# Two dependent products, interleaved bank by bank or issued one after the other

## The chip, the cores and the metric

One Trainium2 chip, all 8 cores, one program on each, with no exchange between them. The time is the device time of the slowest core in microseconds. Each core has TensorE (PE) for matmuls, VectorE (DVE), ScalarE (ACT), GpSimd (POOL) and SyncE (SP), which issues the DMAs. Each engine works through its own instructions in the order of the program and waits on semaphores.

## The reference

The kernel computes one inference step of a two-layer trunk with model width 1024 and hidden width 4096, for 16384 prompt rows, 16 meta rows ahead of them, and 32 sample streams of 64 rows.

```
x = x + pool_mixer(rmsnorm(x))                    # windows 2, 4, 8, 16; 4 groups of 256 x 256 weights
x = x + relu(rmsnorm(x) @ w_up[0])**2 @ w_down[0] # 1024 -> 4096 -> 1024
b, c, v = split(rmsnorm(x) @ w_conv_in)           # 1024 -> 3 x 1024
u = c * v;  y = sum_k conv_w[k] * u[row - 2 + k]  # causal, width 3
x = x + (b * y) @ w_conv_out
x = x + relu(rmsnorm(x) @ w_up[1])**2 @ w_down[1]
return rmsnorm(x), and the last rows of both mixers' states
```

## The kernel before

Each core holds 2048 prompt rows and 256 sample rows as 18 tiles of 128 rows, and a halo tile of which 2 rows matter. The residual X stays in SBUF in f32 for the whole program. The normalised rows lie transposed in hT, bf16. The rows are worked on in five groups: the sample group (tiles 16 and 17, and the halo in layer 0) and four groups of four tiles, 512 columns wide.

The weights come in 20 chunks (`CHUNKS`): eight chunks of 512 hidden columns for the first MLP, four of 256 channels for the convolution mixer, eight for the second MLP. Two buffers W hold two chunks. A chunk is loaded in eight pieces: SP moves one into a stage buffer, POOL casts it to bf16 into W (lines 906 to 919).

An **iteration** (`ITS`) is one chunk with one group of rows; there are 104. In an MLP chunk its first product is four steps "up": each fills one PSUM bank with 8 matmuls (line 571), ACT takes relu into r (line 675), DVE multiplies bank and r into aT (line 786). Its second product is the steps "down", one for each tile and half of the columns, so eight for a full group: each fills a bank with 4 matmuls out of aT (line 582), and DVE adds the bank to X (line 793). In a convolution chunk the first product is two steps "cin" with three banks each, v, u and b, of 8 matmuls (line 596). Behind each stands a chain: ACT copies v (L691), DVE multiplies to u (L810), ACT and DVE form the three taps (L700, L815, L818), ACT keeps the last columns of u (L711, or L706 in the sample group), which waits for DVE's L818, and DVE multiplies with the third bank into gT (L823). The second product is the steps "cout", a bank of 2 matmuls each (line 607), and the same add into X.

For the half iterations of the very last chunk the groups are pairs of tiles, 256 columns wide.

The order of all this is written out once, by `plan()`, as one list of steps, `seq`. All engines walk that list, so each engine has its own work in this order. `rounds()` deals out the product steps: in round `it` it takes the first product of iteration `it` (list a) and the second product of iteration `it - 1` (list b), and `merged(a, b)` places the b steps evenly behind the a steps: up, down, down, up, down, down and so on, or cin, four couts, cin, four couts. `emit()` puts a step into the list and then calls `background()`, which counts slots, one for each product step, and at certain slots adds a piece of the weights, a norm (ACT statistics L633 to L640, then POOL writes hb, L873) or a turn (PE transposes hb, L560, DVE copies it to hT, L774). A norm is taken from its queue at even slots, its turn comes at least 5 slots later. At the start, `plan()` runs the pooling mixer tile by tile, in ticks, with 3 to 6 product steps at the end of each tick.

PSUM's eight banks are handed out in turn over the whole list: the k-th filling waits until filling k - 8 has been read (`wait_bank`). The semaphores of DVE and ACT count banks emptied in the order of the list.

Of the kernel before, what the change touches and what calls it, by code (L numbers as in the profile page):

```python
# [39 lines left out]
def tiles_of(it):  # L40

    ci, g = ITS[it]
    kind, l, q = CHUNKS[ci]
    return GRP[g] + ([HALO] if g == SAMPLE and kind == "mlp" and l == 0 else [])
# [19 lines left out]
def first_half(it):  # L64

    if CHUNKS[ITS[it][0]][0] == "mlp":
        return [("up", it, fb) for fb in range(4)]
    return [("cin", it, jj) for jj in range(2)]


def second_half(it):
    kind = "down" if CHUNKS[ITS[it][0]][0] == "mlp" else "cout"
    return [(kind, it, t, dh) for t in tiles_of(it) for dh in range(2)]


def merged(a, b):

    if not a:
        return list(b)
    out = []  # L80
    for k, step in enumerate(a):
        out.append(step)
        out += b[k * len(b) // len(a):(k + 1) * len(b) // len(a)]
    return out


def plan():
# [60 lines left out]
    def done_first(it):  # L148

        ci = ITS[it][0]  # L150
        if ci + 2 < len(CHUNKS) and all(j <= it for j, e in enumerate(ITS) if e[0] == ci):
            gap = 2 if ci == 0 else 5
            loads.extend([count["slot"] + gap * k, (ci + 2, k)] for k in range(4))

    def done_second(it):
        ci, g = ITS[it]
        kind, l, q = CHUNKS[ci]
        if ci + 2 < len(CHUNKS) and all(j <= it for j, e in enumerate(ITS) if e[0] == ci):
            gap = 2 if ci == 0 else 5
            at = max([count["slot"]] + [e[0] + gap for e in loads])  # L160
            loads.extend([at + gap * k, (ci + 2, 4 + k)] for k in range(4))
        if kind == "mlp" and l == 0 and q == 7:
            to_norm.extend((t, 2) for t in tiles_of(it))
        elif kind == "mlp" and q == 7:
            seq.extend(("final", t) for t in GRP[g])
        elif kind == "conv" and q == 3:
            if g == 3:
                seq.append(("conv_state_out",))
            to_norm.extend((t, 3) for t in GRP[g])

    def rounds():

        for it in range(len(ITS) + 1):
            a = first_half(it) if it < len(ITS) else []
            b = second_half(it - 1) if it else []
            for step in merged(a, b):
                yield step
            if it < len(ITS):
                done_first(it)
            if it:  # L180
                done_second(it - 1)

    def ready(step):
        return all(e in turned for e in needs(step[1]))

    work = rounds()
    ahead = [next(work)]

# [933 lines left out]
```

## Time and profile before

| | us |
|---|---|
| median of 3 runs | 1442.26 |
| lowest and highest | 1441.11, 1588.29 |
| profiled execution | 1442.33 |
| its span, slowest core | 1440.1 |
| spans of the eight cores | 1431.5 to 1440.1 |

The profile is one execution on the slowest core. Times in it count from the first instruction of that core. In a view by groups of instructions, idle time is that of the engine just before them and is put down to what ended it. In the timeline a row gives the start, the time, the engine and line, the operation, output and inputs, and in brackets the idle time before it. A matmul's time there holds its way through the array, so the pace of PE is read from the start of one group to the start of the next. A wait for several semaphores is put down to the one that came last.

### The profile page before, as it was taken

To read this page: it belongs to the slowest core of one execution; us is meant where nothing else is said; L and a number is where in the kernel's file an instruction comes from. 1 tells how busy PE (TensorE), PEld (TensorE's weight loads), DVE (VectorE), ACT (ScalarE), POOL (GpSimd) and SP (SyncE) were. 2 spreads that over 40 slices of the span, in tenths; PEclk is the share of its full clock that TensorE was granted. 3 is DMA by queue.
4 is the path that set the end of the run, shared out by engine and by line. 5 is a ranking of instruction groups with operands and counts; after the bars stand their busy time and mean duration, and the time that the engine had idled before them with its cause. 6 is when DMAs were issued, how large, how long until landed. Compare 5 with 4: busy or idle time off the path is not lost.

```text
span 1440.1 us, 24250 instructions; the slowest of 8 cores (1431.5 to 1440.1 us)
## 1 busy us (share of the span) xinstructions
PE 1336.1 (93%) x7216; PEld 672.1 (47%) x7216; DVE 866.2 (60%) x1399; ACT 394.4 (27%) x867; POOL 308.4 (21%) x382
## 2 busy tenths in 40 slices
PE   0257999999999999999999999899999999999997
PEld 0134554444444444455454454444444444444464
DVE  0245775555556555556877777855555555555576
ACT  1244541111111111254222223531111111111155
POOL 4231111302011120243241212422021120202023
PEclk9977999999999999999999999999999999999999
DMA  8432011503031130211230310133030221302024
GB/s 235 151 117 89 1 33 59 176 1 117 15 103 59 59 94 25 74 60 45 74 118 22 97 60 30 46 103 109 9 118 26 92 74 44 117 1 88 1 104 161
DMA packets 48297, 108.37 MB, mean 75 GB/s; under 512 B 3833, under 2 KB 17273, under 8 KB 48178
## 3 DMA queue, kind: packets, MB, share of 16 engines
q1 hardware_dynamic: 48178, 106.84, 23.7%
q8 instruction: 68, 1.11, 0.3%
q14 instruction: 51, 0.42, 0.1%
HBM read 97.04 MB, written 9.79 MB: 74 GB/s over the span
## 4 chain that ended last, share of the span: by engine, by line
PE 88%; DMA 3%; DVE 3%; ACT 2%; POOL 2%; issue 2%; SPq 0%; DVEq 0%; ACTq 0%; POOLq 0%
PE ps L582 35%; PE ps L571 35%; PE ps L596 12%; PE ps L607 4%; PE ps L560 2%; DMA stage<-w_up 1%; ACT junk L633 1%; DMA psbb<-psb 1%; DMA stage<-w_down 1%; PE ps L548 1%; DMA npool<-h0f 1%; POOL W L906 1%; POOL hb L873 0%; DVE X L770 0%; DVE X L793 0%
## 5 line engine op out<-in xcount | busy, mean ns | idle before, releaser
L582 PE MATMUL ps<-W,aT 128*128 128x512 bf16 x2368 | 566.5, 379 | 1.9 <-DVE aT L786 1.4
L571 PE MATMUL ps<-hT,W 128*128 128x512 bf16 (+2 forms) x2688 | 557.3, 350 | 1.7 <-DVE hT L774 1.7
L793 DVE TENSOR_TENSOR X<-ps,X 128x512 f32<-128x512 f32 (+1 forms) x736 | 477.9, 683 | 9.4 <-PE ps L582 9.2
L786 DVE TENSOR_TENSOR aT<-ps,r 128x512 bf16<-128x512 f32 (+2 forms) x336 | 206.6, 615 | 407.5 <-ACT r L675 404.3
L675 ACT ACTIVATE r<-ps 128x512 f32<-128x512 f32 (+2 forms) x336 | 179.9, 538 | 739.1 <-PE ps L571 705.0
L571 PEld LDWEIGHTS ps<-hT,W 128*128 128x128 bf16 x2688 | 261.9, 98 | 257.5 <-issue 5.4
L582 PEld LDWEIGHTS ps<-W,aT 128*128 128x128 bf16 x2368 | 229.3, 97 | 262.8 <-issue 5.3
L906 POOL TENSOR_SCALAR W<-stage,gcolsb 128x512 bf16<-128x512 f32 x128 | 88.4, 705 | 537.1 <-PE ps L571 437.4
L596 PE MATMUL ps<-hT,W 128*128 128x512 bf16 (+2 forms) x960 | 195.0, 359 | 2.5 <-DVE gT L823 2.4
L596 PEld LDWEIGHTS ps<-hT,W 128*128 128x128 bf16 x960 | 92.8, 97 | 99.1 <-issue 6.4
L873 POOL TENSOR_SCALAR hb<-X,rs 128x1024 bf16<-128x1024 f32 (+1 forms) x56 | 62.5, 1117 | 244.5 <-ACT rs L640 229.3
L633 ACT ACTIVATE junk<-X 128x1024 bf16<-128x1024 f32 (+2 forms) x93 | 97.7, 1050 | 54.1 <-DVE X L770 44.7
L909 POOL TENSOR_SCALAR W<-stage 128x1024 bf16<-128x1024 f32 x64 | 66.8, 1049 | 104.5 <-DMA stage<-w_down 57.3
L915 POOL TENSOR_SCALAR W<-stage,gcolsb 128x256 bf16<-128x256 f32 x96 | 49.2, 531 | 119.4 <-PE ps L596 57.7
L607 PE MATMUL ps<-W,gT 128*128 128x512 bf16 x288 | 70.6, 379 | 0.0
L560 PE MATMUL ps<-identb,hb 128*128 128x128 bf16 x448 | 35.4, 224 | 26.1 <-POOL hb L873 25.2
L521 PE MATMUL ps<-bandsb,h 128*128 128x128 bf16 x16 | 3.5, 308 | 56.6 <-ACT h L655 31.1
L815 DVE SCALAR_TENSOR_TENSOR yb<-u,cwb,yb 128x512 f32<-128x512 f32 (+1 forms) x40 | 29.2, 730 | 38.2 <-ACT yb L700 38.2
L700 ACT ACTIVATE yb<-u,cwb 128x512 f32<-128x512 f32 (+1 forms) x40 | 27.3, 681 | 82.4 <-DVE u L810 82.4
L560 PEld LDWEIGHTS ps<-identb,hb 128*128 128x128 bf16 x448 | 29.6, 100 | 39.1 <-issue 31.9
L607 PEld LDWEIGHTS ps<-W,gT 128*128 128x128 bf16 x288 | 27.2, 97 | 29.3 <-issue 1.9
L774 DVE COPY hT<-ps 128x1024 bf16<-128x1024 bf16 (+1 forms) x56 | 37.1, 663 | 5.6 <-PE ps L560 5.6
(57 smaller groups left out, 414.9 us busy)
## 6 DMA issues: line engine op xcount, KB each, us to landing
stage<-w_up SPq DMA_DIRECT2D x64, 512.0 KB, 4.4
stage<-w_down SPq DMA_DIRECT2D x64, 512.0 KB, 3.9
stage<-w_cin SPq DMA_DIRECT2D x24, 512.0 KB, 4.3
X<-xin SPq DMA_DIRECT2D x18, 512.0 KB, 9.6
y<-yo SPq DMA_DIRECT2D x18, 512.0 KB, 2.7
stage<-w_cout SPq DMA_DIRECT2D x8, 512.0 KB, 3.7
wpf<-w_pool SPq DMA_DIRECT2D x1, 1024.0 KB, 11.7
bandsb<-bands SPq DMA_DIRECT2D x1, 546.0 KB, 8.3
```

Source lines behind the costliest of these rows:

```text
L560: mm = e.transpose(out=to[:, d, 0:128], in_=hb[b][:, d * 128:(d + 1) * 128], identity=ident)
L571: mm = e.matmul(bank(kp)[:, 0:n], w_up_of(ci % 2)[:, d, fb * 128:(fb + 1) * 128], hT[:, d, c0:c0 + n], start=d == 0, stop=d == 7)
L582: mm = e.matmul(bank(kp), aT[it % 2][:, fb, off:off + 128], w_down_of(ci % 2)[:, fb, dh * 512:(dh + 1) * 512], start=fb == 0, stop=fb == 3)
L596: mm = e.matmul(bank(kp + x)[:, 0:n], w_cin_of(ci % 2)[:, sec, d, jj * 128:(jj + 1) * 128], hT[:, d, c0:c0 + n], start=d == 0, stop=d == 7)
L607: mm = e.matmul(bank(kp), gT[it % 2][:, jj, off:off + 128], w_cout_of(ci % 2)[:, jj, dh * 512:(dh + 1) * 512], start=jj == 0, stop=jj == 1)
L633: e.activation(out=junk[0:rows, :], in_=X[0:rows, t, :], func=AF.Square, accum_out=ss[0:rows, col:col + 1]).then_inc(act_st, 1)
L675: e.activation(out=r_sb[kr % 2][:, 0:n], in_=bank(kp)[:, 0:n], func=AF.Relu).then_inc(act_relu, 1)
L786: e.tensor_tensor(out=aT[it % 2][:, fb, 0:n], in0=bank(kp)[:, 0:n], in1=r_sb[kr % 2][:, 0:n], op=ALU.mult).then_inc(dve_ps, 1)
L793: e.tensor_tensor(out=x, in0=bank(kp)[0:R, :], in1=x, op=ALU.add).then_inc(dve_ps, 1)
L873: e.tensor_scalar(out=hb[b][0:R, :], in0=X[0:R, t, :], scalar1=rs[0:R, col:col + 1], scalar2=1.0, op0=ALU.mult, op1=ALU.mult).then_inc(poo ...
L906: op = e.tensor_scalar(out=w_up_of(ci % 2)[:, 2 * piece + a, :], in0=st[:, a * 512:(a + 1) * 512], scalar1=gcols[:, c:c + 1], scalar2=1.0, ...
L909: op = e.tensor_scalar(out=w_down_of(ci % 2)[:, piece - 4, :], in0=st, scalar1=1.0, scalar2=1.0, op0=ALU.mult, op1=ALU.mult)
```

## The change

`merged` is removed. In each round all steps of the first product of iteration `it` come first, and behind them all steps of the second product of iteration `it - 1`.

```diff
-def merged(a, b):
-
-    if not a:
-        return list(b)
-    out = []
-    for k, step in enumerate(a):
-        out.append(step)
-        out += b[k * len(b) // len(a):(k + 1) * len(b) // len(a)]
-    return out
-
-
 def plan():
...
         for it in range(len(ITS) + 1):
             a = first_half(it) if it < len(ITS) else []
             b = second_half(it - 1) if it else []
-            for step in merged(a, b):
+            for step in a + b:
                 yield step
             if it < len(ITS):
                 done_first(it)
```

## Rows read from the trace of the kernel before

**Rows 1.** The page, section 1: busy us, share of the span, instructions.
```profile
PE 1336.1 (93%) x7216; PEld 672.1 (47%) x7216; DVE 866.2 (60%) x1399; ACT 394.4 (27%) x867; POOL 308.4 (21%) x382
```

**Rows 2.** Windows: us; busy PE, PEld, DVE, ACT, POOL; clock, DMA share, GB/s.
```profile
119.60:240.00 120.40, 117.73 (x788) 63.73 (x789) 82.81 (x134) 53.12 (x119) 15.60 (x16) 0.98 0.05 15
240.00:640.00 400.00, 400.00 (x1991) 191.06 (x1989) 227.63 (x367) 79.41 (x152) 75.47 (x101) 1.00 0.25 75
723.90:785.90 62.00, 62.00 (x313) 30.06 (x311) 47.80 (x79) 14.18 (x34) 14.68 (x27) 1.00 0.23 69
870.00:933.00 63.00, 58.10 (x361) 29.82 (x359) 48.73 (x78) 31.80 (x79) 23.65 (x24) 0.97 0.14 43
960.00:1391.40 431.40, 431.19 (x2157) 209.23 (x2156) 246.35 (x399) 84.03 (x161) 60.92 (x74) 1.00 0.20 61
```

**Rows 3.** Timeline of PE in an MLP chunk: start, us, line, [idle before].
```profile
406.07 1.89 PE L571 MATMUL ps<-hT,W 128*128 128x512 bf16 x8
407.80 1.89 PE L582 MATMUL ps<-W,aT 128*128 128x512 bf16 x8
409.52 1.89 PE L571 MATMUL ps<-hT,W 128*128 128x512 bf16 x8
```

**Rows 4.** Timeline of a full convolution iteration, from one first cin to the next.
```profile
703.24 5.34 PE L596 MATMUL ps<-hT,W 128*128 128x512 bf16 x24
...
704.83 2.47 DVE L793 TENSOR_TENSOR X<-ps,X 128x512 f32<-128x512 f32 x4
...
707.22 0.68 DVE L810 TENSOR_TENSOR u<-ps,v_sb 128x512 f32<-128x512 f32 x1
...
708.42 1.89 PE L607 MATMUL ps<-W,gT 128*128 128x512 bf16 x8
...
710.58 0.19 ACT L711 COPY u<-u 128x2 f32<-128x2 f32 x1 [1.87 <-DVE yb L818]
710.60 0.69 DVE L823 TENSOR_TENSOR gT<-ps,yb 128x512 bf16<-128x512 f32 x1
...
717.05 5.34 PE L596 MATMUL ps<-hT,W 128*128 128x512 bf16 x24
```

**Rows 5.** Timeline of the sample group's convolution iteration.
```profile
723.96 2.80 PE L596 MATMUL ps<-hT,W 128*128 128x258 bf16 x24
...
727.38 0.42 DVE L810 TENSOR_TENSOR u<-ps,v_sb 128x256 f32<-128x256 f32 x1
...
729.87 0.38 ACT L691 COPY v_sb<-ps 128x258 f32<-128x258 f32 x1
730.09 2.48 DVE L793 TENSOR_TENSOR X<-ps,X 128x512 f32<-128x512 f32 x4
```

**Rows 6.** Timeline of two norms in the last convolution chunk.
```profile
877.00 1.05 ACT L633 ACTIVATE junk<-X 128x1024 bf16<-128x1024 f32 x1
...
879.00 1.12 POOL L873 TENSOR_SCALAR hb<-X,rs 128x1024 bf16<-128x1024 f32 x1 [21.36 <-ACT rs L640]
...
880.50 0.59 ACT L691 COPY v_sb<-ps 128x512 f32<-128x512 f32 x1
...
881.25 0.69 DVE L810 TENSOR_TENSOR u<-ps,v_sb 128x512 f32<-128x512 f32 x1 [1.25 <-ACT v_sb L691]
```

**Rows 7.** Timeline of PE: the longest wait of that stretch.
```profile
903.59 6.86 PE L596 MATMUL ps<-hT,W 128*128 128x512 bf16 x24 [2.40 <-DVE gT L823]
```

**Rows 8.** Timeline of the first convolution iteration, behind an MLP iteration.
```profile
654.46 2.81 PE L596 MATMUL ps<-hT,W 128*128 128x258 bf16 x24
...
656.72 0.41 DVE L810 TENSOR_TENSOR u<-ps,v_sb 128x256 f32<-128x256 f32 x1
...
659.07 0.19 ACT L706 COPY u<-u 128x2 f32<-128x2 f32 x1 [1.24 <-DVE yb L818]
```

**Rows 9.** Timeline of DVE in a tick of the pooling mixer.
```profile
137.37 0.75 DVE L740 TENSOR_SCALAR h<-X,rs 128x1024 bf16<-128x1024 f32 x1 [0.71 <-ACT rs L640]
```

**Rows 10.** Timeline of PE at the end: the last output banks.
```profile
1426.93 3.61 PE L582 MATMUL ps<-W,aT 128*128 128x512 bf16 x16 [0.54 <-DVE aT L786]
```

## The prediction

> **What bounds the kernel now.** The profiled execution took 1442.33 us, span 1440.1 with 2.2 around it; the median of the three runs is 1442.26, so a sum made against the profile also stands for the median. I read first the busy shares: TensorE (PE) is busy for 93% of the span, VectorE (DVE) for 60% [rows 1]. Then the busy time by stretch [rows 2]: from 240 to 640 us and from 960 to 1391 PE is busy to within 0.2 us of the whole, at full clock. From 119.6 to 240 it is idle for 2.7 us in all, and in the convolution chunk at 723.9 to 785.9 for none. Only from 870 to 933, where the last convolution chunk runs beside norms and turns, is it idle for 4.9 us with the clock at 0.97. So there is hardly any waiting for a new order to take away: 4.9 + 2.7 us, some clock, and half a microsecond before the last four output banks [rows 10]. The question is whether plain order makes new waits.
>
> **What moves.** A step's place in the plan is counted in slots, and `background` hangs pieces, turns and norms on the slot number, not on the kind of step. Both orders begin an iteration with a step of the first product, which is the only one whose readiness counts, and both give it the same number of steps. So every norm, turn, piece and final keeps its slot, SP issues the same DMAs in the same order, and no instruction is added or lost; only product steps change places inside an iteration. DVE and ACT follow the same new order. One thing moves on POOL: the weights of chunk c+2 wait for the last "up" of chunk c, which now ends about 5 us earlier (twelve banks of 13.8 us, the last "up" done after 6.9 instead of 12.1). The transfers start earlier; PE waits for none of them before, so this is costed at nothing, and covered by PE being full [rows 2].
>
> **MLP iterations.** Eight matmuls of an "up" bank take 1.73 us, two "down" banks also 1.73 [rows 3]. In plain order PE spends 6.9 us on four "up" banks and 6.9 on eight "down" banks. DVE adds four banks in 2.47 us [rows 4], so 0.62 each against the 0.865 that PE needs for one: DVE keeps up even in the run of eight, and PSUM's eight banks are never all full. Cost zero. What hides it is 0.25 us per bank; without that, a run of eight would lag by 2 us at most, still inside eight banks.
>
> **Convolution iterations.** A full one takes 13.8 us of PE (703.24 to 717.05) [rows 4]: two "cin" of 5.18 and eight "cout" banks of 0.43. Here DVE needs 0.62 for an add of which PE makes one in 0.43, and the adds stand behind the chain of the second "cin". Put T at the end of that "cin" (708.42). gT starts at T+2.2 and its bank is free at T+2.9. Plain order puts eight "cout" banks behind it; the eighth needs that very bank and PE comes to it at 7 x 0.43 = T+3.0. It fits, by 0.1 us. The eight adds end at about T+7.6; the next "cin" needs DVE for its u at T+3.46+3.46+0.4 = T+7.3. Late by 0.3, and taken up by slack in the second chain. I take zero for full iterations.
>
> The Trainium skill, page "Perfetto Trace Analysis", section "Optimization Strategy", says that regimes bound by different engines may gain from being interleaved, which speaks against this change. The rows agree that the two products press on different engines in the convolution (0.43 on PE, 0.62 on DVE). If nothing buffered it, that rule would make the sum 16 x 8 x (0.62 - 0.43) = 24 us longer; by the bank count it is not.
>
> **The sample iteration behind a full one** (chunks q = 1, 2, 3) is different. Its two "cin" take PE only 2.6 us each. Before, its first chain starts at 727.38 and DVE is free again at 730.09, 2.7 us, and the second v copy starts on ACT at 729.87, 2.5 us after the first u [rows 5]; four adds hid that. In plain order DVE comes at T+7.6, frees at T+10.3, the second u can start at 10.75 (v copy 0.38 and the small copy behind it), its gT ends at T+13.5. PE has by then put out both "cin" (T+8.7) and seven "cout", and wants the eighth bank at T+11.75. It stands for 1.8 us, and the next "cin" for 0.2 more on the first add. 3 x 2.0 = **+6.0 us**. Bounds: 0 (if DVE comes early) and 3 each.
>
> **Norms and turns in the last convolution chunk.** ACT takes 3.1 us from a norm's start (877.00) until POOL has hb (879.00 + 1.12) [rows 6]. In each iteration a norm sits at slot 0 and one at slot 2, and a turn at slot 7 uses the latter. Before, slot 2 was ahead of the second "cin", so that norm went ahead of the second v copy, and the turn had 5 us of "cin" as cover. Now slot 2 is behind the second "cin": ACT first does v, yb and the copy L711 of that "cin", which waits for DVE. The first norm still delays the v copy. Behind two norms it began 3.5 us after the first (877.00, 880.50), and u 0.75 later (881.25) [rows 6]; behind one, u comes about 0.75 later than PE would allow. So L711 comes at u+3.4 [rows 4] = T+2.8, and hb is ready at T+6.0. PE reaches the turn after six "cout" and one turn, T+3.2, and waits 2.8 us. This happens in the iterations of groups 0 and 1 (2 x 2.8). In the second a third norm, behind a weight cast of about 1 us on POOL, makes its turn wait 0.9 more. For group 3 and the first "up" iteration with norms 8 to 11 packed between four short "up" banks I add 0.7 and 2.6. Sum 9.8, in place of the 4.9 idle before, of which 2.4 were a wait for gT [rows 7] that the new order does not have: **+4.9**. Bounds: -3 and +10.
>
> Clock: behind the 2.40 us wait 24 matmuls took 6.86 us where others of that form take 5.34 [rows 4, 7], so one drop from 2.4 towards 1.2 GHz costs 1.5. Two such waits in place of one: **+1.5** (0 to 4).
>
> The first convolution iteration has the same pattern with a "down" phase behind it: its turn at slot 7 wants the norm of slot 2. Its "cin" starts at 654.46, u at 656.72 and the copy L706, which waits for DVE, at 659.07: 2.35 after u and 4.6 after the start [rows 8]. With norm 8 behind it (1.75, half of the 3.5 that two took [rows 6]), the second v copy and the small one, the second u starts 7.2 after the start, its L706 at 9.6 and the norm at 9.7; hb is there at 12.8. PE reaches the turn after 5.3 for both "cin", 5.2 for six "down" banks and about 0.5 for a turn, at 11.0: **+1.8** (0 to 3).
>
> **Start-up**, 120 to 240 us. Ticks of the pooling mixer take 3, 5 or 6 steps; these now come as three "up" in one and five "down" in the next. The next tick's statistics stand on ACT behind the last relu, and DVE waits for them (0.71 before [rows 9]). DVE is busy 69% there [rows 2]. I take **+1** (-2 to +5). **Tail**: the last "up" bank comes earlier, the 0.54 us wait goes [rows 10], **-0.5** (-1 to 0).
>
> Sum: 6.0 + 4.9 + 1.5 + 1.8 + 1.0 - 0.5 = +14.7, so 1442.3 + 14.7 = **1457 us**, +1.0%.
>
> **Rivals.** (a) The chance of the forecast, stalls at those named places, is 0.68; its own range is 1447 to 1467. (b) Buffers hide it: the sample stall is absent (ACT and DVE a little earlier than I count), and the norm region only trades one wait for another or loses its 4.9 and 1.5. Best case 1442.3 - 4.9 - 1.5 - 1 - 0.5 = 1434, typical 1440. For it: the 2.4 us wait for gT is really caused by norms placed ahead of the second v copy. Against: the turn then loses its cover. Chance 0.17. (c) Start-up costs more: PE is idle 2.7 us there now, and with DVE delayed by ACT in every second tick of twelve, 1.5 each gives +9 on top, 1466. Chance 0.08. (d) Slower by over 2%: the eighth "cout" bank. My margin in full iterations is 0.1 us. If gT ends 1 us later than I count, each of 16 runs of eight stands 0.9 us and, with the clock falling behind each for 0.5 to 1.5, gives 16 x 1.9 = 30, with the rest 1487. It decides from the point at which gT is free later than T+3.0. Against: that chain starts 0.4 us behind PE's bank of u and nothing stands ahead of it [rows 4]. Chance 0.07.
>
> To (d) belongs a page of the Trainium skill, "TensorE: Matmul & The Clock Gate", section "A second HAM failure mode: psum-queue depth-cycling": small pauses between groups of matmuls that cycle through the banks can make the clock swing and cost throughput between bursts. No row here shows that: where PE cycled through all banks in this trace the clock was 1.00 [rows 2].
>
> That the diff does nothing isn't open: the order is what it edits.
>
> **Numbers.** A measurement of this kernel tells about 2% (29 us) from no change. Within 2% lie (a), (b), (c): 0.92. Slower: (d) 0.07. Faster: only 8 us of waits exist in the stretches touched, so 0.01. The range runs from 1438, inside (b), to 1474, above (c) and the upper bounds of the two large terms.
>
> **What would show it.** In the trace after: PE at 400.0 of 400 in the first MLP stretch (if not, the count for MLP is wrong); three waits of "cout" L607 for gT L823 of about 2 us; turns L560 waiting for hb L873 for about 3 us twice between 870 and 930; no wait of L596 for gT; DVE waiting less for relu in MLP; POOL's W casts released about 5 us earlier. Waits of L607 in every convolution iteration would be (d); none at all (b).

## The result, and the profile after

The changed kernel is slower: by the runs of both kernels the ratio is 1.0177, with a 95% interval of 1.0133 to 1.0221. That it is slower is clear of noise; whether by less or more than 2% is not. Its profiled execution took 1467.13 us against 1442.33. Two runs of each kernel stand behind the ratio, 1467.13 and 1467.29 against 1441.11 and 1442.26; the two others of each, up to 1678 us, are left out, as the cores of one die showed a lower clock in them. The forecast was 1457.

The first section of the page of the changed kernel:

```profile
PE 1339.9 (91%) x7216; PEld 670.8 (46%) x7216; DVE 896.3 (61%) x1399; ACT 393.0 (27%) x867; POOL 307.5 (21%) x382
```

Against [rows 1] PE's work is the same, 7216 matmuls, and its share fell from 93% to 91%. The windows of the slowest core show where (columns as in [rows 2]):

```profile
119.70:240.00 120.30, 114.37 (x767) 61.29 (x768) 81.13 (x131) 52.53 (x120) 16.11 (x16) 0.98 0.05 15
240.00:640.00 400.00, 400.00 (x1979) 190.76 (x1978) 239.53 (x366) 79.48 (x152) 75.29 (x101) 1.00 0.24 75
...
870.00:956.00 86.00, 73.76 (x422) 36.32 (x421) 60.02 (x98) 35.33 (x87) 23.62 (x24) 0.96 0.12 38
960.00:1391.40 431.40, 431.40 (x2135) 205.87 (x2134) 257.08 (x392) 81.95 (x153) 67.24 (x82) 1.00 0.21 65
```

The two long MLP stretches are full of matmuls as before [rows 2]. PE is idle for 5.9 us in the start-up window, against 2.7, and for 12.2 us around the last convolution chunk, where it was idle for 4.9. These windows do not hold quite the same work in both kernels; the next table compares like with like.

Since both orders give every round the same matmuls, the starts of the rounds can be laid side by side. A **round** `it` is what the prediction calls an iteration: the first product of `it` with the second of `it - 1`. The table goes from the start of a round's first product to the start of a later one, median of the six cores with a complete record; it is worked out from the matmuls of the traces, so its numbers stand in no single view. Medians do not add up exactly; on the two profiled slowest cores the whole is 24.8.

| stretch | before | after | more |
|---|---|---|---|
| start-up, rounds 1 to 6 | 103.7 | 108.5 | 4.8 |
| rounds 7 to 39, MLP | 430.8 | 430.8 | 0.0 |
| round 40, first cin | 13.7 | 15.6 | 1.9 |
| rounds 41 to 43 | 41.9 | 44.5 | 2.5 |
| rounds 44 to 55, three sample rounds in them | 147.5 | 154.2 | 6.7 |
| rounds 56 to 60, norms and turns | 75.3 | 82.8 | 7.5 |
| rounds 61 to 94, MLP | 426.8 | 426.8 | 0.0 |
| rounds 95 to 102, half rounds from 96 on | 59.5 | 59.0 | -0.5 |
| from round 103 to the end | 20.8 | 22.8 | 2.0 |

Within the stretches, the 2.5 us of rounds 41 to 43 lie in round 42, but for 0.05. The three sample rounds (45, 50, 55) grew by 1.9 to 2.1 us each, 6.0 in all. Of the full rounds from 43 to 53 those behind another full round grew by 0.05 or 0.06 us each, those behind a sample round by nothing, and round 54 by 0.2. Cores of one run lie within 0.1 us of one another in the MLP stretches, but mostly within 1.4 us in start-up and within 0.9 in rounds 44 to 55. In rounds 56 to 60 they can fall apart by 1.3 to 2 us: before the change two of six cores took 73.9 and the others 75.2 to 75.5.

From the waits of PE in the whole span of the slowest core (total us, times, longest):

```profile
PE ps L549 <- POOL hb L862: 32.4, 11, 7.5
...
PE ps L596 <- DVE gT L812: 7.1, 4, 1.9
...
PE ps L560 <- DVE hT L763: 3.7, 3, 1.7
```

(The lines moved up by 11: L596 is cout, L585 cin, L549 the turn, L812 gT, L862 hb, L799 u, L680 the v copy, L700 the copy of u, L622 a norm's statistics, L782 the adds.) Most of the first is the front end of the pooling mixer, where the waits of turns for hb took 25.2 us in 10 times over the whole span before the change. Four waits of cout for gT are new. Three are the sample rounds; here is the first, in the timeline:

```profile
729.48 3.62 PE L596 MATMUL ps<-W,gT 128*128 128x512 bf16 x16
...
731.55 0.69 DVE L812 TENSOR_TENSOR gT<-ps,yb 128x512 bf16<-128x512 f32 x1
732.16 4.86 DVE L782 TENSOR_TENSOR X<-ps,X 128x512 f32<-128x512 f32 x8
732.99 5.43 PE L585 MATMUL ps<-hT,W 128*128 128x258 bf16 x48
...
737.01 0.41 DVE L799 TENSOR_TENSOR u<-ps,v_sb 128x256 f32<-128x256 f32 x1
...
738.25 3.36 PE L596 MATMUL ps<-W,gT 128*128 128x512 bf16 x14
...
739.71 0.37 ACT L680 COPY v_sb<-ps 128x258 f32<-128x258 f32 x1
...
742.81 0.42 DVE L812 TENSOR_TENSOR gT<-ps,yb 128x256 bf16<-128x256 f32 x1
743.16 4.87 DVE L782 TENSOR_TENSOR X<-ps,X 128x512 f32<-128x512 f32 x8
743.38 0.59 PE L596 MATMUL ps<-W,gT 128*128 128x512 bf16 x2 [1.77 <-DVE gT L812]
```

Eight adds keep DVE until 737, both chains follow one another with the second v copy in between, PE issues seven of the eight couts (14 matmuls) and stands for 1.77 us until the bank of the second gT is free. That is the order that the prediction worked out from [rows 4, 5].

The first rows show the full round ahead of it. With T = 729.48, the second gT ends at T+2.76. The eight couts run through in 3.62 us without a pause: the last starts at T+3.02. But the next cin starts at 732.99, T+3.51, and not at T+3.46, where the couts end. Its first bank is the one of the first cout, and that is read by the first of DVE's adds, which starts behind gT at T+2.68 and takes about 0.68. PE began 0.15 us behind the end of gT in the wait above, and does so here behind the end of that add. So the 0.05 us of a full round is lost at the next cin, behind the first add, and not at the eighth cout.

The turn that waits for its norm, in round 57:

```profile
892.95 1.05 ACT L622 ACTIVATE junk<-X 128x1024 bf16<-128x1024 f32 x1
...
895.47 0.69 DVE L799 TENSOR_TENSOR u<-ps,v_sb 128x512 f32<-128x512 f32 x1 [1.91 <-ACT v_sb L680]
895.98 1.89 PE L596 MATMUL ps<-W,gT 128*128 128x512 bf16 x8
...
898.84 0.19 ACT L700 COPY u<-u 128x2 f32<-128x2 f32 x1 [1.86 <-DVE yb L807]
...
898.94 1.05 ACT L622 ACTIVATE junk<-X 128x1024 bf16<-128x1024 f32 x1
...
900.93 1.12 POOL L862 TENSOR_SCALAR hb<-X,rs 128x1024 bf16<-128x1024 f32 x1 [4.87 <-ACT rs L629]
...
902.30 0.61 PE L549 MATMUL ps<-identb,hb 128*128 128x128 bf16 x8 [3.12 <-POOL hb L862]
902.74 1.66 PE L596 MATMUL ps<-W,gT 128*128 128x512 bf16 x4
904.19 11.63 PE L585 MATMUL ps<-hT,W 128*128 128x512 bf16 x48
...
922.35 0.61 PE L549 MATMUL ps<-identb,hb 128*128 128x128 bf16 x8 [3.50 <-POOL hb L862]
922.79 1.24 PE L596 MATMUL ps<-W,gT 128*128 128x512 bf16 x4
924.46 1.01 PE L549 MATMUL ps<-identb,hb 128*128 128x128 bf16 x8 [0.43 <-DVE hT L763]
925.26 11.34 PE L585 MATMUL ps<-hT,W 128*128 128x512 bf16 x48
```

With T = 895.98 the copy L700 comes at T+2.9 and hb is ready at T+6.1; the forecast had T+2.8 and T+6.0. Behind each of the two waits the granted clock is 0.50 for a while, 1.2 of 2.4 GHz. Two couts usually show as 1.03 us, a turn as 0.61 and two cins as 10.52: so 1.7 us went to the clock behind the first wait and 1.4 behind the second. In round 60 three more waits of turns follow, of 1.87, 0.57 and 0.95 us, where the kernel before has 0.52 and 0.95.

### The profile page after: what moved, and what is told of

The parts are those of the page before. It is cut to its first block, busy times and chain, and to the rows that moved or that the text cites. A ratio compares the mean times of both kernels' runs of the same rounds, so it can differ in the third digit from the quotient of the medians.

```text
span 1464.9 us, 24250 instructions; the slowest of 8 cores (1457.0 to 1464.9 us)
## 1 busy us (share of the span) xinstructions
PE 1339.9 (91%) x7216; PEld 670.8 (46%) x7216; DVE 896.3 (61%) x1399; ACT 393.0 (27%) x867; POOL 307.5 (21%) x382
## 4 chain that ended last, share of the span: by engine, by line
PE 82%; DVE 5%; ACT 4%; DMA 4%; issue 3%; POOL 2%; SPq 1%; DVEq 0%; ACTq 0%; POOLq 0%
PE ps L560 33%; PE ps L571 33%; PE ps L585 11%; PE ps L596 3%; ACT junk L622 2%; PE ps L549 1%; DVE X L782 1%; DMA stage<-w_up 1%; DMA psbb<-psb 1%; DVE X L759 1%; DMA stage<-w_down 1%; DMA npool<-h0f 1%; POOL W L895 1%; ACT sd L625 1%; POOL hb L862 0%
## 5 line engine op out<-in xcount | busy, mean ns | idle before, releaser
L571 PE MATMUL ps<-W,aT 128*128 128x512 bf16 x2368 | 527.7, 379 | 0.6 <-DVE aT L775 0.6
L560 PE MATMUL ps<-hT,W 128*128 128x512 bf16 (+2 forms) x2688 | 517.9, 350 | 3.7 <-DVE hT L763 3.7
L782 DVE TENSOR_TENSOR X<-ps,X 128x512 f32<-128x512 f32 (+1 forms) x736 | 485.8, 686 | 55.6 <-PE ps L571 54.6
L585 PE MATMUL ps<-hT,W 128*128 128x512 bf16 (+2 forms) x960 | 192.0, 359 | 0.0
L585 PEld LDWEIGHTS ps<-hT,W 128*128 128x128 bf16 x960 | 92.5, 97 | 97.6 <-issue 7.8
L862 POOL TENSOR_SCALAR hb<-X,rs 128x1024 bf16<-128x1024 f32 (+1 forms) x56 | 63.0, 1125 | 264.8 <-ACT rs L629 213.8
L622 ACT ACTIVATE junk<-X 128x1024 bf16<-128x1024 f32 (+2 forms) x93 | 97.6, 1049 | 77.0 <-DVE X L759 51.3
L596 PE MATMUL ps<-W,gT 128*128 128x512 bf16 x288 | 69.5, 382 | 7.2 <-DVE gT L812 7.1
L549 PE MATMUL ps<-identb,hb 128*128 128x128 bf16 x448 | 36.2, 227 | 36.6 <-POOL hb L862 32.4
L549 PEld LDWEIGHTS ps<-identb,hb 128*128 128x128 bf16 x448 | 29.9, 101 | 51.1 <-issue 44.5
L596 PEld LDWEIGHTS ps<-W,gT 128*128 128x128 bf16 x288 | 26.6, 97 | 39.9 <-issue 15.8
L799 DVE TENSOR_TENSOR u<-ps,v_sb 128x512 f32<-128x512 f32 (+1 forms) x40 | 25.4, 634 | 30.5 <-PE ps L585 22.6
```

What stands on the lines that cost most here:

```text
L549: mm = e.transpose(out=to[:, d, 0:128], in_=hb[b][:, d * 128:(d + 1) * 128], identity=ident)
L560: mm = e.matmul(bank(kp)[:, 0:n], w_up_of(ci % 2)[:, d, fb * 128:(fb + 1) * 128], hT[:, d, c0:c0 + n], start=d == 0, stop=d == 7)
L571: mm = e.matmul(bank(kp), aT[it % 2][:, fb, off:off + 128], w_down_of(ci % 2)[:, fb, dh * 512:(dh + 1) * 512], start=fb == 0, stop=fb == 3)
L585: mm = e.matmul(bank(kp + x)[:, 0:n], w_cin_of(ci % 2)[:, sec, d, jj * 128:(jj + 1) * 128], hT[:, d, c0:c0 + n], start=d == 0, stop=d == 7)
L596: mm = e.matmul(bank(kp), gT[it % 2][:, jj, off:off + 128], w_cout_of(ci % 2)[:, jj, dh * 512:(dh + 1) * 512], start=jj == 0, stop=jj == 1)
L622: e.activation(out=junk[0:rows, :], in_=X[0:rows, t, :], func=AF.Square, accum_out=ss[0:rows, col:col + 1]).then_inc(act_st, 1)
```

## Experiments

Theory A: the time is lost at a few named places, each a wait with a distance in banks or slots that plain order made too short. Theory B: it is lost all over, by the order as such. Theory C, at single places: an engine there is simply too slow for the work, and a wait removed comes back under another name. All edits that say no other are against the changed kernel, where `merged` is put back and `order` chooses. Stretches are the medians of the cores, as in the table above. Where no ratio is given the kernel was run once, and a difference inside the spread of the cores given there says little.

### Which rounds

```diff
-            for step in a + b:
+            for step in order(it, a, b):
 # e1_conv_back
+    return merged(a, b) if 40 <= it <= 60 else a + b
 # e2_mlp_only
+    return a + b if 10 <= it <= 39 or 61 <= it <= 95 else merged(a, b)
```

> Interleaved order in the rounds 40 to 60 (all in which a convolution product is issued), plain order in the rest. By profile the changed kernel is 24.8 us longer than the kernel before. Theory A, every microsecond is lost at a few named places: the stretch from the first cin to the second MLP gives back its 18.7 us (1.9 in the first convolution round, 2.6 in the three behind it, 2.0 to 2.2 in each of three sample rounds, 7.5 with the norms), so 1448.5, +0.4% against before; no wait of cout for gT is left and the turns wait as before the change. Theory B, the time is lost all over, by the order as such: at most half of it returns, 1455 to 1460.

Measured: 1447.72 us, ratio 1.0041 (1.0026 to 1.0056). Every convolution stretch is back at its old value (13.7, 41.9, 147.5, and 73.9 with the norms, the lower of the two values that cores of the kernel before show), start-up and tail stay at 108.5 and 22.8. So about 19 of the 25 us are the convolution rounds.

> Plain order only in the full MLP rounds (10 to 39 and 61 to 95), interleaved order at the start, in the convolution and in the last rounds. Theory A: PE hides the order there completely, time as before the change, 1442 (1441 to 1443.5), and the first MLP stretch takes 430.8 us in both orders. Theory B: 5 to 10 us longer than before, as two thirds of the program's matmuls stand here.

Measured: 1441.73 us, ratio 0.9997 (0.9986 to 1.0007). Both MLP stretches take 430.8 and 426.8. Plain order in 65 of the 104 rounds costs nothing that can be measured; theory B is out.

### The sample rounds: a distance in banks, or DVE's pace

```diff
 # e3_two_couts
+    return a[:1] + b[:2] + a[1:] + b[2:] if it in (45, 50, 55) else a + b
```

> The changed kernel, but in the three sample rounds (45, 50, 55) two of the eight cout banks stand between the two cins, six behind. Theory A, distance in banks: the bank of the second cin's gT is no longer needed by the last cout but by the next cin's second bank, about 2.6 us of PE later, and DVE fills its wait for the second v copy with two adds; the three waits for gT of 1.8 to 1.9 go, each round loses 2.0 to 2.2, in all 6.5, span 1458.5. Theory C, DVE's pace: DVE needs 0.62 us for an add and PE 0.43 for its bank, and the same adds are to be done in the same rounds, so the wait only moves to another bank and the span stays within 1.5 of 1464.9.

Measured: 1461.6 us, span 1459.4. All three waits for gT in the sample rounds are gone, and only the one in round 42 is left in the waits of PE from 640 to 965:

```profile
PE ps L611 <- DVE gT L827: 1.7, 1, 1.7
```

Rounds 44 to 55 take 149.3 instead of 154.2: 4.9 of the 6.7 returned, not all of the 6.5 that theory A had. What stays are pieces of 0.1 to 0.3 us behind couts, where PE comes to banks that DVE has only just read. So the bank distance makes the wait; DVE's pace (0.62 us for an add, 0.43 for a bank) leaves a small rest.

How close the full rounds are to that wait was tried by making gT later on purpose.

```diff
 # e13_late_gT (e14_late_gT_before: the same in the kernel before)
+                e.tensor_copy(out=spare, in_=identf)
                 e.wait_ge(pe_ps, it_after[it - 2])
                 e.wait_ge(pe_ps, kp + 3)
 # e15_later_gT (e17_later_gT_before: the same in the kernel before)
+                for c in range(0, 176, 44):
+                    e.tensor_copy(out=spare[:, c:c + 44], in_=identf[:, 0:44])
```

> The changed kernel with one more copy on DVE, 128 x 128 f32 from a constant into a spare tile, ahead of each multiplication into gT, about 0.2 us. Theory A, bank distance: in the changed kernel the bank of gT is free 0.1 us before PE wants it in full rounds, so now every one of the 13 full convolution rounds shows a wait of cout for gT of 0.1 to 0.3 us and the three sample rounds wait 0.2 to 0.5 more; rounds 40 to 55 in all 3 to 6 us longer than in the changed kernel. Theory B, there is more slack than that: at most the sample rounds grow, under 1.5 in all.

> The same extra copy in the kernel before (interleaved). Theory A: four couts stand behind each cin and the gT bank is wanted only in the next cin, 5 us later, so the copy is hidden in the full rounds and rounds 40 to 55 grow by less than 1 us. Theory B, DVE is nearly the bound in the convolution in any order: 2 us or more.

Measured: 1466.6 and 1440.92 us; rounds 43 to 55 took within 0.3 us what they took without the copy, and PE showed no wait for gT in the kernel before. The probe failed: the timeline of the first has gT 0.86 us behind the start of the operation before it, exactly as without the copy (709.74 and 710.60 in the trace of before).

```profile
761.90 0.75 DVE L823 SCALAR_TENSOR_TENSOR yb<-u,cwb,yb 128x512 f32<-128x512 f32 x1
762.57 0.22 DVE L825 COPY spare<-identfb 128x128 f32<-128x128 f32 x1
...
762.76 0.69 DVE L829 TENSOR_TENSOR gT<-ps,yb 128x512 bf16<-128x512 f32 x1
```

It says nothing on the margin. With four copies gT did come later:

> The changed kernel with four small copies on DVE, 128 x 44 f32, ahead of each multiplication into gT, since one copy of 0.22 us fitted into a pause of DVE and moved nothing; four should make gT 0.4 to 0.5 us later. Theory A, bank distance: in a full round the last of eight couts now waits for gT by 0.3 to 0.5 us and in the sample rounds by 0.8 more than before (two chains); rounds 43 to 55 grow by 5 to 9 us. Theory B, the margin is wider or DVE's lag is caught elsewhere: under 2.5 us.

> The same four copies in the kernel before. Theory A: four couts after a cin leave 5 us until the gT bank is wanted, but DVE has 12.8 us of chains and adds in a round of 13.8, and 0.9 more fills it; growth of rounds 43 to 55 under 1.5 us. Theory B, DVE's pace decides in both orders: both kernels grow alike.

```profile
770.04 0.75 DVE L823 SCALAR_TENSOR_TENSOR yb<-u,cwb,yb 128x512 f32<-128x512 f32 x1
770.71 0.46 DVE L826 COPY spare<-identfb 128x44 f32<-128x44 f32 x4
...
771.07 0.69 DVE L830 TENSOR_TENSOR gT<-ps,yb 128x512 bf16<-128x512 f32 x1
```

Here gT starts 1.03 us behind, so 0.17 late, less than the 0.4 to 0.5 that I wanted. In plain order (1470.93 us) rounds 47, 48, 52 and 53 lose 0.23 us each against the kernel before, where the changed kernel loses 0.05, so the delay of 0.17 came through whole. Of it only 0.06 was paid at the eighth cout, which started at T+3.08 instead of T+3.02: there the margin was 0.1 us, as forecast. The rest was paid at the next cin, behind the first add (T = 768.82, the next cin at 772.50, T+3.68):

```profile
768.82 3.68 PE L612 MATMUL ps<-W,gT 128*128 128x512 bf16 x16
...
771.67 4.86 DVE L798 TENSOR_TENSOR X<-ps,X 128x512 f32<-128x512 f32 x8
...
772.50 10.52 PE L601 MATMUL ps<-hT,W 128*128 128x512 bf16 x48
```

In the kernel before (1443.23 us) the same full rounds grew by 0.00, and the three sample rounds by 0.8, 0.5 and 0.8. The other rounds do not show the rule so purely: in plain order rounds 44 and 49 grew by 0.4, 54 by 0.6, 42 and 43 by over 1 each, 46 and 51 by nothing. From round 43 to 55, the sum that the theories were about, the copies cost 3.5 us in plain order and 2.2 interleaved. For plain order that is between theory B's 2.5 and theory A's 5, with a delay under half of what A reckoned with; interleaved, it is over the 1.5 of theory A. So the margins of a full round are shown. DVE's pace counts too, in both orders, wherever a sample round makes DVE the fuller engine.

### Norms and turns

```diff
 # e4_norms_ahead: before "return seq"
+    for e in ((17, 3), (1, 3)):
+        i = next(i for i, s in enumerate(seq) if s[0] == "norm" and s[1:3] == e)
+        j = max(j for j in range(i) if seq[j][0] == "norm")
+        seq.insert(j + 1, seq.pop(i))
```

> The changed kernel, but in the rounds 57 and 58 the second norm stands beside the first, ahead of the second cin, as it did in effect before the change. Theory A, order on ACT: the waits of turns for hb of 3.1 and 3.5 us shrink below 0.5; the second v copy comes 1.75 later and may leave a wait for gT of up to 2 in each round; net 2 to 5 us back, span 1460 to 1463. Theory C, ACT is full in these rounds: the wait keeps its size under another name, span within 1 of 1464.9.

Measured: 1466.21 us, the stretch of rounds 56 to 60 at 81.2 instead of 82.8. The waits of PE from 640 to 965:

```profile
PE ps L615 <- DVE gT L831: 7.3, 5, 1.8
PE ps L568 <- DVE gT L831: 5.6, 2, 3.0
PE ps L568 <- POOL hb L881: 2.3, 3, 1.0
```

The waits for hb of 3.1 and 3.5 us are gone, and two waits of turns for the bank of gT, 3.0 and 2.6, stand in their place: a wait traded for another. The 1.6 us gained lie inside the spread of the cores there, and the span, 1464.0, is where theory C had it. With two norms between two cins, ACT is late for one of them wherever they stand. That leads to spreading the norms out.

```diff
 # e7_norms_apart: interleaved everywhere; e10_plain_apart: plain everywhere
-        if to_norm and len(to_turn) < NHB and n % 2 == 0:
-            to_turn.append((n + 5, norm(*to_norm.pop(0))))
+        apart = bool(to_norm) and to_norm[0][1] == 3
+        if to_norm and len(to_turn) < NHB and n % (4 if apart else 2) == 0:
+            to_turn.append((n + (7 if apart else 5), norm(*to_norm.pop(0))))
```

> The kernel before (interleaved everywhere), but the norms of the second MLP come at every fourth slot instead of every second and their turns 7 slots behind instead of 5. Theory A, what is lost from 870 to 933 us is lost to norms that stand too thick on ACT: the stretch from the first cin of round 56 to the first up of round 61 falls from 75.4 us by the 4.9 of idle time and the 1.5 of clock, to 69 to 71, and the whole to 1436 to 1438. Theory C, ACT has enough time there and each wait comes from the place of a single norm: other waits appear, the stretch stays above 74, the time within 1.5 of 1442.

Measured: 1437.33 us, ratio 0.9967 (0.9954 to 0.9979), faster than the kernel before by 0.3%. The window that showed 58.10 us of PE at a clock of 0.97 [rows 2] now shows

```profile
870.00:933.00 63.00, 63.00 (x372) 32.61 (x371) 51.11 (x82) 30.64 (x75) 21.92 (x24) 1.00 0.20 60
```

The stretch falls from 75.3 to 65.4, more than expected, and the MLP rounds behind it rise from 426.8 to 432.4, as part of the turns now stands there; net 4.3.

> The same thinning of the norms in the changed kernel (plain order). Theory A: the waits of turns for hb of 3.1 and 3.5 us go, since a turn now comes 7 slots behind its norm, and the stretch of rounds 56 to 60 falls from 82.8 to 71 to 75, span 1453 to 1457. Theory C, plain order itself costs there: the stretch stays above 79.

Measured: 1458.32 us; the stretch falls from 82.8 to 70.1, a little below the 71 to 75 expected, the rounds behind rise to 432.1, net 7.4. In the waits of PE hb has 2.4 us in two places instead of 8.1 in four. So the thickness of the norms on ACT makes the long waits. It is not the whole cost of plain order there: with thin norms in both orders, rounds 56 to 94 take 502.2 us in plain order and 497.8 interleaved, still 4.4 more, where it was 7.5 with thick ones. What makes up that rest was not taken apart.

```diff
 # e9_norm15_later: before "return seq"
+    for what, at in ((("norm", 15, 2), ("cin", 42, 1)), (("turn", 15, 2), ("cin", 43, 1))):
+        i = next(i for i, s in enumerate(seq) if s[:3] == what)
+        s = seq.pop(i)
+        seq.insert(seq.index(at) + 1, s)
```

> The changed kernel, but the norm of tile 15 stands behind the second cin of round 42 instead of ahead of it, and its turn one round later. In the changed kernel PE waits 1.7 to 1.8 us for gT in round 42 and the rounds 41 to 43 take 44.5 us against 41.9. Theory A, a norm ahead of the second v copy makes gT late: the wait goes and the rounds take 42 to 42.5. Theory C, it is the lag of DVE from the turns before: 44 or more.

Measured: 1466.29 us; the wait in round 42 is gone and rounds 41 to 43 take 42.7 instead of 44.5, just above the 42 to 42.5 of theory A. The remaining 0.7 over the kernel before was not looked into.

### The start

```diff
 # e12_start_norm: before "return seq"
+    for i in range(len(seq) - 2):
+        if seq[i][0] == "norm" and seq[i][2] == 1 and seq[i + 1][0] == "turn" and seq[i + 2][0] == "up":
+            seq[i:i + 3] = [seq[i + 1], seq[i + 2], seq[i]]
```

> The changed kernel, but in ticks of the pooling mixer whose product steps begin with an up, the tick's norm stands behind that up instead of ahead of its turn. In the changed kernel rounds 1 to 6 take 108.5 us against 103.7. Theory A, the relu behind a norm's statistics holds up DVE's adds by about 2 us in ticks of one up and five downs, and that makes the next hT late: 105 to 107. Theory C, the norm's own way to its turn is the short one: it comes later now, turns wait for hb and the stretch takes 109 or more.

Measured: 1460.07 us; rounds 1 to 6 take 102.2, against 108.5 and against 103.7 in the kernel before, so more came back than theory A had (105 to 107), and more than the change had cost. In the changed kernel DVE waited for relu like this in a tick of one up and five downs, and the next hT came 1.71 us late:

```profile
184.93 0.29 ACT L625 ACTIVATE sd<-ss,epsb 128x1 f32<-128x1 f32 x1
185.46 0.60 ACT L664 ACTIVATE r<-ps 128x512 f32<-128x512 f32 x1
...
186.16 0.69 DVE L775 TENSOR_TENSOR aT<-ps,r 128x512 bf16<-128x512 f32 x1 [1.97 <-ACT r L664]
186.76 3.07 DVE L782 TENSOR_TENSOR X<-ps,X 128x512 f32<-128x512 f32 x5
...
192.21 0.68 DVE L763 COPY hT<-ps 128x1024 bf16<-128x1024 bf16 x1
...
193.25 5.34 PE L560 MATMUL ps<-hT,W 128*128 128x512 bf16 x24 [1.71 <-DVE hT L763]
```

Five adds stand behind one multiplication, that behind one relu, and that behind a norm's statistics. With the relu ahead of the statistics, the same multiplication and adds, and the same "up" behind them, read

```profile
180.41 0.68 DVE L793 TENSOR_TENSOR aT<-ps,r 128x512 bf16<-128x512 f32 x1
...
181.01 3.07 DVE L800 TENSOR_TENSOR X<-ps,X 128x512 f32<-128x512 f32 x5
...
187.57 5.34 PE L578 MATMUL ps<-hT,W 128*128 128x512 bf16 x24 [0.24 <-issue]
```

### The tail

```diff
 # e8_last_round
+    return merged(a, b) if it == 103 else a + b
 # e11_tail_pairs
+    return a[:2] + b[:2] + a[2:] + b[2:] if 96 < it <= 103 else a + b
```

> The changed kernel, but the very last round with two products (103) is interleaved. By the trace the tail from there on is 2.0 us longer than before the change (22.8 against 20.7). Theory A, a ring: in the half rounds two adds wait for four multiplications, these for four relus, these for two statistics, and those for the adds of the round before; a turn of that ring takes 7.08 us where PE's round takes 6.95, so the lag of DVE behind PE grows through all seven rounds and a last round in the old order gives back only a part, 0.5 to 1.3. Theory B, only the order of the last round counts: the tail is 20.7 again.

Measured: 1464.65 us; tail 22.4, so 0.4 of the 2.0 returned, just under the 0.5 to 1.3 of theory A, and by far not all.

> The changed kernel, but the half rounds 97 to 103 are dealt out in pairs: two up, two down, two up, two down. Theory A, the ring of 7.08 us: two adds, and with them a tile's statistics, no longer stand behind all four multiplications, the ring is shorter than PE's round of 6.95, and the tail returns to 20.7 (20.4 to 21.2). Theory B, only strict one by one order helps: tail 22 or more.

Measured: 1464.04 us; tail 20.7 (20.5 to 21.4 by core). In the changed kernel the first statistics of a half round wait for DVE's adds, and mostly start at 7.08 us intervals, while PE's rounds start at 6.95:

```profile
1407.96 1.06 ACT L622 ACTIVATE junk<-X 128x1024 bf16<-128x1024 f32 x1 [1.82 <-DVE X L782]
...
1415.04 1.06 ACT L622 ACTIVATE junk<-X 128x1024 bf16<-128x1024 f32 x1 [1.82 <-DVE X L782]
```

The first of them start 6.55 us behind the start of round 96 and 8.65 behind the start of round 103: a lag of 2.1 us, the size of the tail's growth. About half of it comes from these intervals (one of them is 7.36); the other half arises in one step, as the adds of the first half round come in (1400.00 to 1407.96). In pairs they come at PE's pace, 6.94 apart:

```profile
1419.26 1.05 ACT L637 ACTIVATE junk<-X 128x1024 bf16<-128x1024 f32 x1
...
1426.20 1.05 ACT L637 ACTIVATE junk<-X 128x1024 bf16<-128x1024 f32 x1
```

### The best of both

Interleaved order, the norms of e7 and the ticks of e12 in one kernel.

> The kernel before (interleaved) with the thinner norms of the second MLP (alone 1437.3) and, in the ticks of the pooling mixer whose product steps begin with an up, the norm behind that up. In plain order the latter took the rounds 1 to 6 from 108.5 to 102.2. Theory A: the statistics ahead of a relu cost in both orders, before 103.7, now 101 to 102.5, the whole 1435 to 1436.5. Theory C: interleaved order has no such loss, nothing changes, 1437.3, or hb comes too late, 1438 or more.

Measured: 1435.66 us, ratio 0.9951 (0.9937 to 0.9966) against the kernel before, the fastest here. Rounds 1 to 6 take 101.5, where e7 has 104.0. The statistics ahead of a relu cost in interleaved order too. With both orders relieved of them, plain order (e12) is 0.7 us longer there, against 4.8 before: so they are most of what the change cost at the start.

## Why the prediction was right or wrong, point by point

**What held and what failed.** The forecast had the sign, and the sum was +14.7 where the chip gave +24.8. PE hid the order in the MLP rounds (0.0 in both stretches, and e2), and the two kinds of wait that it named came at the places named: three waits of cout for gT in the sample rounds, two long waits of turns for hb. In MLP, DVE waited less for relu (134.0 us from 240 to 640, against 169.1), and POOL's casts started 5.2 us earlier in a round, as forecast. Three steps failed, and make 8.8 of the missing 10 us: start-up was mis-sized, round 42 was put at nothing, and the tail had the wrong sign. In all three the prediction followed PE's matmuls through the new order and not the queues of ACT and DVE. The measured time lies at the upper edge of case (a) and beside the 1466 of case (c). The latter is luck: (c) has 10 us at the start, where 4.8 were lost.

**The tail failed as a step, with its sign.** The forecast was -0.5, argued from PE and its last wait. That wait did not go (0.64 us, against 0.54 in [rows 10]), and the tail grew by 2.0. The step left out that DVE's adds now stand behind all four multiplications, whose relus stand behind two statistics, which wait for the adds: a ring of 7.08 us beside a round of 6.95. The lag of the statistics reached 2.1 us, and pairs took the growth away (e8, e11). The half rounds on PE's side gained 0.5.

**Start-up was mis-sized: +1 forecast, +4.8 measured**, just inside its bound of +5. The cause named, statistics on ACT ahead of what DVE waits for, was the right one (e12, e16), but the step took it to stand behind the last relu of a tick; it is the first relu, behind the norm of its own tick, with up to five adds behind it. Rival (c) had the mechanism and a larger price, 9 us on top.

**Rounds 41 to 43 were put at nothing, without a reason, and cost 2.5.** The norm of tile 15 stands between the two cins of round 42 on ACT, the same pattern that the prediction priced in the last chunk. Moved behind both, it gave back 1.8 (e9); for the rest no run shows the cause.

**Norms in the last chunk: +4.9 and +1.5 for the clock, 6.4 forecast, 7.5 measured** (82.8 against 75.3). The two waits were 3.12 and 3.50, against 2.8 each; the third norm's was 0.43 against 0.9; group 3 had none, against 0.7; and the first "up" iteration had 3.4, against 2.6. That is 10.4 us of waits on the slowest core, for 9.8 forecast. The clock took 1.7 and 1.4 behind the two waits, and 1.5 behind the one of the kernel before: +1.6, as forecast. The step said that the old wait of a cin for gT would not come back, and it didn't.

**Sample rounds: +6.0 forecast, 6.0 measured.** The wait is 1.77 to 1.94 against 1.8. gT's bank was said to be free at T+13.5; with T = 729.48 it was free at 743.23, T+13.75.

**First convolution round: +1.8 forecast, 1.9 measured**, by the path forecast. With the round's start at 659.04, hb was ready at +12.7 (forecast 12.8), and the turn started 0.25 us later, as it does behind the other waits for hb:

```profile
670.65 1.12 POOL L862 TENSOR_SCALAR hb<-X,rs 128x1024 bf16<-128x1024 f32 x1 [3.80 <-ACT rs L629]
...
672.02 0.61 PE L549 MATMUL ps<-identb,hb 128*128 128x128 bf16 x8 [1.91 <-DVE hT L763]
```

The view puts the wait down to the copy to hT, which ended last; but the turn waits for hb and for the bank of the second gT, and that was long free.

**Full rounds: zero forecast, 0.05 measured, 0.2 in one.** The margin of 0.1 us at the eighth cout was real (e15). The 0.05 is lost one bank further on, where the next cin needs the bank that the first add reads. The prediction counted that add for the sample rounds, as 0.2, but not for the full ones; by its own T+2.9 and 0.62 it comes to T+3.5 against T+3.46. It was right to see a mechanism here that decides case (d): 0.17 us more on DVE was paid in full in rounds 47, 48, 52 and 53. The page "TensorE: Matmul & The Clock Gate" of the Trainium skill, section "A second HAM failure mode: psum-queue depth-cycling", cited there for a clock that swings when matmul groups pause at the banks, did not come to bear: in those rounds PE paused for 0.05 us and its clock was 1.00. The clock did fall behind the waits of 3 us in rounds 57 and 58, where the window reads 0.96.

**The rule of the Trainium skill on interleaving regimes** ("Perfetto Trace Analysis", section "Optimization Strategy") was weighed at 24 us for an unbuffered convolution and set aside for the bank count. The bank count priced the full rounds well, 0.05 against the 1.5 each in that estimate. In direction the rule agrees with the trace: every stretch outside the MLP rounds got longer, but for the half rounds (-0.5), and the start and the tail were forecast at +1 and less. That the measured 24.8 is so near the 24 is luck, as the estimate is for 16 convolution rounds alone.

## What to carry to other kernels

When a product is split off from another that it was interleaved with, follow each engine's own queue through the new order, not only the matmuls': a run of banks that PE hides easily puts a run of reads behind one late operation on DVE or ACT. Where two engines and the buffers between them form a ring (here adds, statistics, relus, multiplications), compare its time with the period of the bound engine: here it was longer by 2%, the lag grew with the rounds and was paid at the end. And where background work makes the only visible waits, space it out before touching the order of the main work: that was worth 4.8 us here, while plain order gained nothing in any stretch but the half rounds.

## What the runs showed of the hardware that I had not expected

An independent copy of 0.22 us on DVE between two operations of which the second waits for the first on a semaphore cost nothing: the second started 0.86 us behind the first's start with the copy and without. Four smaller ones, which together took 0.46 us, delayed it by 0.17. So at this link of the chain DVE had room for 0.2 to 0.3 us of work that does not depend on it; other links were not tried.
